# Half of the scale and shift sums on TensorE, wk's low part on VectorE, and another order around tiles 0 to 3

**Trace summary.** The page is one execution under the profiler, slowest core; times in us unless marked ns, Lnnn a source line. Parts: engine busy times, 40 slices in busy tenths (PEclk is TensorE's granted clock), DMA queues, the critical chain, the costliest instruction groups (busy, mean ns, idle before and its releaser), DMA issues.

```text
span 578.3 us, 10353 instructions; the slowest of 8 cores (572.8 to 578.3 us)
## 1 busy us (share of the span) xinstructions
PE 512.6 (89%) x3256; PEld 457.1 (79%) x3256; DVE 428.2 (74%) x612; ACT 332.7 (58%) x518; POOL 200.1 (35%) x155
## 2 busy tenths in 40 slices
PE   2349468999999999979889999999999999999995
PEld 1236246878787878758589999999999999999995
DVE  1898465889897989859798998666545568667865
ACT  4550645768585858593586725347666736434352
POOL 1453411464555545446692627396000000000000
PEclk9997759999999999998999989999999999999999
DMA  7992445434343433262223330652344647698501
GB/s 217 293 334 114 108 146 162 143 117 147 109 147 114 141 123 102 110 215 100 73 74 147 111 124 23 225 214 91 129 147 146 201 169 287 215 306 289 186 27 73
DMA packets 21271, 89.58 MB, mean 155 GB/s; under 512 B 3409, under 2 KB 3537, under 8 KB 15458
## 3 DMA queue, kind: packets, MB, share of 16 engines
q1 hardware_dynamic: 20354, 83.68, 42.8%
q0 software_dynamic: 576, 4.19, 2.1%
q10 hardware_dynamic: 288, 1.05, 0.5%
HBM read 87.87 MB, written 1.05 MB: 154 GB/s over the span
## 4 chain that ended last, share of the span: by engine, by line
PE 63%; DVE 15%; issue 8%; ACT 7%; DMA 3%; POOL 2%; DVEq 1%; ACTq 1%; SPq 0%; POOLq 0%
PE ps L711 12%; PE ps L713 12%; PE ps L712 12%; PE ps L689 3%; PE ps L691 3%; PE ps L690 3%; PE ps L635 3%; DVE w_lo L1509 3%; PE ps L636 3%; PE ps L637 3%; DMA xt<-xt 2%; DVE scale_out L1470 2%; PE ps L627 2%; PE ps L604 1%; PE ps L885 1%
## 5 line engine op out<-in xcount | busy, mean ns | idle before, releaser
L1509 DVE TENSOR_TENSOR w_lo<-stage,w_hi 128x1024 fp32r<-128x1024 f32 x82 | 111.2, 1374 | 47.3 <-ACT w_hi L1056 47.2
L1056 ACT ACTIVATE w_hi<-stage 128x1024 fp32r<-128x1024 f32 x82 | 85.4, 1056 | 93.7 <-PE ps L713 89.0
L2040 POOL TENSOR_TENSOR m_sum<-m_sum,m_part 128x512 f32<-128x512 f32 x56 | 75.2, 1357 | 109.0 <-ACT m_part L1068 108.8
L711 PE MATMUL ps<-h_own_hi,w_hi 128*128 128x256 f32 (+1 forms) x384 | 110.4, 288 | 1.8 <-DVE w_lo L1509 1.8
L712 PE MATMUL ps<-h_own_lo,w_hi 128*128 128x256 f32 (+1 forms) x384 | 109.0, 284 | 0.0
L713 PE MATMUL ps<-h_own_hi,w_lo 128*128 128x256 f32 (+1 forms) x384 | 108.8, 283 | 0.0
L711 PEld LDWEIGHTS ps<-h_own_hi,w_hi 128*128 128x128 f32 x384 | 73.1, 190 | 2.6 <-issue 2.4
L713 PEld LDWEIGHTS ps<-h_own_hi,w_lo 128*128 128x128 f32 x384 | 73.1, 190 | 0.0
L712 PEld LDWEIGHTS ps<-h_own_lo,w_hi 128*128 128x128 f32 x384 | 72.7, 189 | 0.3 <-issue 0.2
L635 PE MATMUL ps<-wk_hi,h 128*128 128x512 f32 x112 | 46.2, 413 | 15.9 <-POOL wk_lo L2022 15.9
L689 PE MATMUL ps<-kw_hi,xn_hi 128*128 128x512 f32 x112 | 45.9, 410 | 10.4 <-ACT m_part L1068 7.6
(11 more groups left out here) (268 smaller groups left out, 1373.7 us busy)
## 6 DMA issues: line engine op xcount, KB each, us to landing
stage<-chunks SPq DMA_DIRECT2D x41, 1024.0 KB, 5.1
xs<-xr SPq DMA_DIRECT2D x16, 512.0 KB, 4.8
xt<-xt SPq DMA_DIRECT2D x16, 512.0 KB, 5.9
xr_s<-xr SPq DMA_DIRECT2D x12, 512.0 KB, 4.2
scale_w<-ada_scale SPq DMA_DIRECT2D x8, 512.0 KB, 15.5
shift_w<-ada_shift SPq DMA_DIRECT2D x8, 512.0 KB, 15.1
gate_w<-ada_gate POOLq DMA_DIRECT2D x4, 1024.0 KB, 7.3
gk_in<-gk SPq DMA_DIRECT2D x9, 256.0 KB, 6.2
```

Of the source, the lines that this page charges most:

```text
L711: pe.matmul(bank, lhs[0], rhs[0], start=first, stop=False)
L1056: act.activation(w_hi[w_slot(n)][:, :, cols], stage[n % STAGES][:, :, cols], ACT.Copy).then_inc(chunk_hi, 1)
L1509: dve.tensor_tensor(w_lo[w_slot(n)][:, :, cols], stage[n % STAGES][:, :, cols], w_hi[w_slot(n)][:, :, cols].bitcast(F32), ALU.subtract).th ...
L2040: pool.tensor_tensor(m_sum[1][:, c, :], m_sum[1][:, c, :], m_part[n % 2][:, :], ALU.add).then_inc(m_bwd_added, 1)
```

**Old kernel.**

| | us |
|---|---|
| median of 3 runs | 579.54 |
| the profiled execution's own time | 579.86 |
| its span, slowest core (core 2) | 578.3 |
| spans of the 8 cores | 572.8 to 578.3 |
| TensorE busy | 512.6 (89%) |
| VectorE busy | 428.2 (74%) |
| ScalarE busy | 332.7 (58%) |
| GpSimd busy | 200.1 (35%) |
| TensorE busy from 0 to 97 us | 53.74 of 97.00 |
| TensorE busy from 97 to 400 us | 287.14 of 303.00 |
| TensorE busy from 400 to 578 us | 171.67 of 178.00 |

**Task.**

```python
ada = jax.nn.silu(c) @ w_ada[l] + b_ada[l]
shift, scale, gate = jnp.split(ada[:, None, :], 3, axis=-1)
h = rms_norm(x, g_pre[l]) * (1.0 + scale) + shift
proj = h @ w_in[l]          # k, q, v, lr_f, lr_b and the other parts
...
la_f = log_sigmoid(lr_f @ gk_up_fwd[l] + gk_bias_fwd[l]) / 16
# per 64 tokens: k * exp(decay to the end), times v, summed along the sequence
```

**Patch.**

- The even blocks of scale and shift are stored in another layout, and TensorE sums them: 8 fp32 matmuls with the block as weights and one column of silu(c) as the moving side, into one column of a bank. The odd blocks stay with VectorE.
- The low part of wk is made on VectorE, straight from wk; GpSimd's subtraction and ScalarE's scaled copy are gone.
- Tile 1's low-rank product and its logits get their own halves and bank, so they no longer wait for tile 0's.
- The lists of the engines are put in another order: rows of tiles 0 and 1 are split later, the sums of squares of tiles 2, 3 and 4 later, and the first four far products stand ahead of the norms of tiles 2 and 3.

```diff
 # TensorE
+            def ada_columns(w, k, loads):
+                n = k // 2
+                pe.wait_ge(ada_loaded[k], 16 * loads)
...
+                block = w[k].rearrange("p (a b) -> p a b", a=KT)
+                for j in range(KT):
+                    last = pe.matmul(ps[:, COLUMN_BANK[n % 2], 0:1], block[:, j, :], c_act[:, j:j + 1], start=(j == 0), stop=(j == KT - 1))
+                last.then_inc(ada_done, 1)
...
+            scale_columns(0)
             spread_rstd(0)
             spread_rstd(1)
+            scale_columns(2)
...
-            for k in range(KT):
+            both_keys(0)
+            scale_columns(4)
+            both_keys(1)
+            both_keys(2)
+            scale_columns(6)
+            for k in range(3, KT):
                 both_keys(k)
             low_rank(0)
-            for k in range(KT):
+            low_rank(1)
+            shift_columns(0)
+            shift_columns(2)
...
+            shift_columns(4)
...
+            shift_columns(6)
+            for k in range(4, KT):
                 low_rank_shift(k)
-                key_shift(k)
+            key_shift(4)
+            key_shift(5)
             gate_logits(0)
-            low_rank(1)
+            key_shift(6)
+            gate_logits(1)
+            key_shift(7)
             shift_keys(0)
             shift_keys(1)
-            gate_logits(1)
             suffix(0)
             suffix(1)
+            for n in range(2):
+                far_product(n)
             spread_rstd(2)
+            for n in range(2, 4):
+                far_product(n)
             spread_rstd(3)
             low_rank(2)
...
 # ScalarE
-                act.activation(wk_hi[:, k, :], wk_in[:, k, :], ACT.Copy, scale=h_scale[:, k:k + 1])
-                if k >= 2:
-                    act.wait_ge(wk_ready, k - 1)
-                act.activation(wk_scaled[k % 2][:, :], wk_in[:, k, :], ACT.Copy, scale=h_scale[:, k:k + 1]).then_inc(wk_hi_ready, 1)
+                act.activation(wk_hi[:, k, :], wk_in[:, k, :], ACT.Copy, scale=h_scale[:, k:k + 1]).then_inc(wk_hi_ready, 1)
...
             split_kw(0)
+            sum_squares(2)
             decay(1)
             split_kw(1)
+            sum_squares(3)
+            bwd_share(0)
+            bwd_share(1)
             split_h(2)
             split_gk(1)
-            sum_squares(4)
+            bwd_share(2)
+            bwd_share(3)
             low_rank_hi(2)
             split_h(3)
+            sum_squares(4)
             log_abs(2)
             log_exp(2)
             log_ln(2)
             sum_squares(5)
             log_hi(2)
             sum_squares(6)
...
 # VectorE
+                if k % 2 == 0:
+                    dve.wait_ge(ada_done, k // 2 + 1)
+                    dve.scalar_tensor_tensor(h_scale[:, k:k + 1], ps[:, COLUMN_BANK[k // 2 % 2], 0:1], vecs[:, V_GPRE + k:V_GPRE + k + 1],
+                                             scale_base[:, k:k + 1], ALU.mult, ALU.add).then_inc(scale_ready, 1)
+                    return
...
+            def split_wk(k):
+                dve.wait_ge(wk_hi_ready, k + 1)
+                dve.scalar_tensor_tensor(wk_lo[:, k, :], wk_in[:, k, :], h_scale[:, k:k + 1], wk_hi[:, k, :].bitcast(F32),
+                                         ALU.mult, ALU.subtract).then_inc(wk_ready, 1)
...
             diagonal(0)
+            scale_unit(1)
             norm_xt(0)
             diagonal(1)
+            scale_unit(2)
             norm_xt(1)
             split_h(0)
+            split_wk(0)
             split_h(1)
-            for k in range(1, 5):
-                scale_unit(k)
-            split_rows(0)
+            split_wk(1)
+            scale_unit(3)
+            split_wk(2)
...
             inverse_rms(1)
             diagonal(2)
-            decay_keys(1)
+            fwd_share(0)
             norm_xt(2)
-            split_kw(1)
+            fwd_share(1)
             diagonal(3)
             split_h(2)
+            fwd_share(2)
             split_gk(1)
             norm_xt(3)
+            fwd_share(3)
```

More of the change, by code:

```diff
@@ L248, in build_program @@
     scale_out = nc.alloc_sbuf_tensor_at("scale_out", [P, D], BF16, offset=pair_place[1]).ap()
-    wk_scaled = [nc.alloc_sbuf_tensor_at(f"wk_scaled{i}", [P, DK], F32, offset=at).ap() for i, (_, at) in enumerate(la_place)]
     assert acc_place[1][1] == acc_place[0][1] + 4 * DK
@@ L330, in build_program @@
     vecs_loaded, shift_ready = sem("vecs_loaded"), sem("shift_ready")
-    c_spread = sem("c_spread")
+    c_spread, ada_done = sem("c_spread"), sem("ada_done")
     ada_loaded = [sem(f"ada_loaded{k}") for k in range(KT)]
@@ L404, in rows_of, with lr_at, logits_bank, units_done @@
         return xs if t in (0, FAR - 1) else xr
+    def lr_at(t):
+        return 2 * P if t == 1 else 0
+    def logits_bank(t):
+        return M_BANK[1] if t == 1 else Z_BANK
+    def units_done(k):
+        return sum(1 + j % 2 for j in range(k + 1))
+    COLUMN_BANK = (S_BANK, M_BANK[1])
     WLR_PIECES = (slice(0, 6), slice(6, KT))
@@ L423, in m_before @@
         b = (it - 3) // 2
-        return range(0) if it < 3 else range(KT * b + 2, KT * b + 4) if it % 2 else range(KT * b + 6, KT * b + KT)
+        return range(0) if it < 4 else range(KT * b + 2, KT * b + 4) if it % 2 else range(KT * b + 6, KT * b + KT)
     def m_behind(it):
         b = (it - 2) // 2
+        if it == 2:
+            return range(4)
         return range(0) if not 2 <= it <= FAR + 1 else range(KT * b + 4, KT * b + 6) if it % 2 else range(KT * b, KT * b + 2)
@@ L471, in load_shift @@
             def load_shift(k):
-                sp.wait_ge(scale_ready, 2 * k + 2)
+                sp.wait_ge(scale_ready, 1 + units_done(k))
                 sp.dma_start(shift_w[k][:, :], shift_d[k]).then_inc(ada_loaded[k], 16)
@@ L592, in spread_c, with scale_columns, shift_columns @@
                     pe.matmul(ps[:, K_BANK[j]], ones[0:1, :], c_row[0:1, 512 * j:512 * j + 512], start=True, stop=True).then_inc(c_spread, 1)
+            def ada_columns(w, k, loads):
+                n = k // 2
+                pe.wait_ge(ada_loaded[k], 16 * loads)
+                if w is scale_w and k == 0:
+                    pe.wait_ge(consts_round, 1)
+                elif w is scale_w and n >= 2:
+                    pe.wait_ge(scale_ready, 1 + units_done(k - 4))
+                elif w is shift_w and n < 2:
+                    pe.wait_ge(scale_ready, 1 + units_done(KT - 4 + k))
+                elif w is shift_w:
+                    pe.wait_ge(shift_ready, units_done(k - 4))
+                block = w[k].rearrange("p (a b) -> p a b", a=KT)
+                for j in range(KT):
+                    last = pe.matmul(ps[:, COLUMN_BANK[n % 2], 0:1], block[:, j, :], c_act[:, j:j + 1], start=(j == 0), stop=(j == KT - 1))
+                last.then_inc(ada_done, 1)
+            def scale_columns(k):
+                ada_columns(scale_w, k, 1)
+            def shift_columns(k):
+                ada_columns(shift_w, k, 2)
             def low_rank_shift(k):
-                pe.wait_ge(shift_ready, 2 * k + 2)
+                pe.wait_ge(shift_ready, units_done(k))
                 if k == 0:
@@ L620, in low_rank @@
                 pe.wait_ge(h_ready, t + 1)
-                if t >= 1:
+                if t >= 2:
                     pe.wait_ge(lr_ready, t)
-                halves = ps[:, R_BANK, 0:2 * P].rearrange("p (a b) -> p a b", a=2)
+                halves = ps[:, R_BANK, lr_at(t):lr_at(t) + 2 * P].rearrange("p (a b) -> p a b", a=2)
                 for k in range(KT):
                     if t == 0:
-                        pe.wait_ge(wlr_ready, 2 if k < WLR_PIECES[1].start else 3)
+                        pe.wait_ge(wlr_ready, 1 if k < WLR_PIECES[1].start else 2)
                     last = pe.matmul(halves, wlr[:, k, :], h_both[t % 2][:, :, k, :], start=(k == 0), stop=(k == KT - 1))
@@ L654, in gate_logits @@
                 pe.wait_ge(gk_ready, t // 2 + 1)
-                pe.wait_ge(xt_normed, t + 2 if t >= 2 else 2)
-                pe.matmul(ps[:, Z_BANK], lr_split[:, :], gk_split[:, :], start=True, stop=True).then_inc(z_done, 1)
+                if t == 1:
+                    pe.wait_ge(shift_ready, units_done(KT - 1))
+                else:
+                    pe.wait_ge(xt_normed, t + 2)
+                pe.matmul(ps[:, logits_bank(t)], lr_split[:, :], gk_split[:, :], start=True, stop=True).then_inc(z_done, 1)
             def suffix(t):
@@ L697, in own_low_rank @@
                 pe.wait_ge(lr_ready, FAR)
-                pe.wait_ge(wlr_ready, 1)
+                pe.wait_ge(wlr_ready, 3)
                 for k in range(KT):
@@ L762, in both_keys @@
                 keys_of(1, range(k, k + 1))
-            for k in range(KT):
+            both_keys(0)
[4 more added lines that the diff above has]
+            for k in range(3, KT):
                 both_keys(k)
             low_rank(0)
-            for k in range(KT):
+            low_rank(1)
+            shift_columns(0)
```

(118 more changed lines are left out.)

5 lines of the change are left out of this document (2 added, 3 removed).

**Forecast.** VectorE's order was taken to bound 23 to 46 us; of about 12 us gained at the first logits much is given back, leaving tile 3's logits about 4.5 us sooner. Predicted 575.0 us, 569.5 to 579.5.

**Effect.** Slower: a run takes 6.4% more time than it did.

The changed kernel takes 615.99 us (median of 4 runs, 614.4 to 619.76) against 579.50 us: a ratio of 1.064, 95% interval 1.058 to 1.070. The forecast was 575.0 us.

The account below looks back on a forecast made before the run.

Parts of the forecast that it names:

- what is lost ahead of the dense part would reach the end: After the first 100 us TensorE is nearly always busy, so gains or losses ahead of it should reach the end.
- The way to a slower kernel that I named: Serial loads slip another 8 us as far products hold back tile 2's and 3's norms: 583 us; slower 0.13.
- The prediction took shift sums off VectorE: Ahead of the first logits: four shift sums leave VectorE, while shift blocks can't come sooner, DMA being full to 46 us.
- The keys end about 7 us sooner: Stretch 23 to 46 us: 6.4 us out of VectorE, 5.1 us in, GpSimd's 1.48 us off the path.
- VectorE bounded the stretch: From 23 to 46 us VectorE's order sets the time, busy 21.99 of 23.00 us.
- The low part itself: Eight low parts of wk put on VectorE before 46 us, half-sized, an estimated 5.1 us.
- The stops ahead of the norms: VectorE stops for scale blocks 1 and 2 ahead of the first norms, some 5 us, with slack to absorb them.
- The first logits near 51 us: Tile 0's logits come near 51 us instead of 60.35, as four shift sums leave VectorE.
- A bank of its own for tile 1's logits: Tile 1's logits follow tile 0's after 1.5 us instead of 4.25; about 12 us are gained there.
- What is given back: Later sums of squares delay chained loads: tile 2's norm some 3 us sooner, not 12; tile 3's logits about 4.5 us.

**Why the prediction was wrong.**

I had forecast 575.0 us, 569.5 to 579.5, with 0.78 on faster; it is 616.0 us. In its undisturbed time (the slowest core with a mean granted clock of 0.95 or more, median of the runs) it is 603.2 against 578.6 us, 24.6 us slower. That what is lost ahead of the dense part would reach the end was right: core 2 was 21.8 us late at tile 3's logits and 25.1 us at the end. The way to a slower kernel that I named, 583 us because loads slip behind far products at the low clock, has some 4 us in it and not the largest cause.

**The main cause is the column sums on TensorE, above all the four of shift.** The prediction took shift sums off VectorE and entered nothing for them on TensorE. With all eight taken back alone, the undisturbed time went from 603.2 to 593.5 us, 9.7 of the 24.6 us; put into a kernel otherwise close to the old one, they made it 11.2 us slower (582.0 to 593.2 us). With the four of shift alone taken back it was 594.9 us: 8.3 us are theirs. A sum is eight fp32 matmuls with 128 columns of weights and one moving column, in the trace 16 matmuls of 109 ns at the high clock and 204 ns at the low one: 1.7 to 3.3 us, where VectorE's instruction takes 1.22 to 1.28 us. A recorded matmul with 512 moving columns takes 0.47 us in the shift products of the kernel before, at the high clock, so one with a single column still costs nearly a quarter of that. I read this as the price of loading the weights; no run varied it. The Trainium skill, in "TensorE: Matmul & The Clock Gate", section "LDWEIGHTS (loading the stationary operand)", counts a weight load by its columns, an estimated 107 ns for 128. The 109 ns from one matmul to the next at the high clock agree with it; the 204 ns at the low clock are nearly twice as much, and the trace records 187 to 338 ns for one weight load of these sums, overlapped with its neighbours. There the measurement decides.

**The clock was low around them.** From 52 to 71 us TensorE was busy without a gap on core 2, but its granted clock was at the low one of its two levels (0.50) from about 58.4 to 61.8 us, right behind the first two shift sums, and again from about 65.3 us. The shift products of two blocks, which take 1.9 us at the high clock (0.94 us each in the kernel before), took 3.45 us there. In the kernel that differs by the column sums alone the clock was 0.58 from 52 to 56 us against 1.00 without them, with more busy time, not less. How much of the 9.7 us is the clock and how much the sums' own time was not separated.

**"The keys end about 7 us sooner": not so, and on most cores wrong in sign.** They ended 4.2 us later on core 2 (52.61 against 48.45 us), between 1.3 us sooner and 5.1 us later over the eight cores. The terms that I named don't make 7 us either: sums and row splits taken out (6.4 us), low parts of wk put in (5.1 us) and GpSimd's 1.48 us off the path are 2.8 us. That VectorE bounded the stretch was right: it was busy 21.99 of 23.00 us. But relief of it ends where it waits: after the change it was busy 12.59 us and stopped 8.4 us for three sums of TensorE. Two of these sums took TensorE over 3 us each, and, by the length of its products, it was at the low level until 41.1 us, where before it had been at the high one by 27.8 us. With the column sums, the new order and VectorE's stops ahead of the norms all taken back, and VectorE still making wk's low part, the keys did end sooner, by 3.2 us on core 2 (1.3 to 4.8 us over the cores). The low part itself was priced a little low: eight of 0.64 us estimated, 0.75 us measured.

**The stops ahead of the norms: seen, under-sized, and nearly harmless alone.** VectorE now waits for scale blocks 1 and 2 before the norms of tiles 0 and 1; I gave this 5 us with slack to absorb it. Tile 1's norm came 10.6 us later; 4.34 us of the wait went to TensorE's sum of block 2, 3.44 us to the load of block 1. Moving both stops behind the norms gave 1.8 us only, about as much as runs differ; TensorE was then the limit (busy 20.73 of 23.00 us).

**"The first logits near 51 us": 75.0 us measured.** This is the step that failed most. From the end of the keys to tile 0's logits core 2 took 22.4 us where it had taken 11.9 us: 8.5 us of column sums, with nothing entered for them, and slower products behind them. Even with all sums back on VectorE the logits came at 63.5 us. There the two row splits (the low parts of the normed rows of tiles 0 and 1), 1.28 us each, stand among the shift sums; I had taken them out of the stretch before the keys and not put them in again behind it.

**A bank of its own for tile 1's logits gave 1.2 us, not 2.75.** Tile 1's logits came 3.03 us after tile 0's on core 2, where it had been 4.25 us, for a shift product and ScalarE's and VectorE's split of the low-rank result still stand between them.

**What is given back was right in its mechanism.** I expected the later sums of squares to take 9 us of a gain of 12 ahead of tile 2's norm, which was to start 3 us sooner; it started 20.9 us later. From tile 0's logits to tile 2's norm core 2 took 21.7 us against 15.5 us, so 6.2 us were lost, and putting back the old order of sums of squares and far products brought 6.3 us at the end. The term was a little too large; what it was to be taken from did not exist.

Together, by the undisturbed time: column sums 9.7, order 6.3, stops 1.8, another 3.4 us that only the three together bring back, and 3.4 us in what stayed changed: 24.6 us. Where those last 3.4 us come from is open; the row splits among the shift sums and two key products moved ahead of the logits both show in the trace, and neither was tried alone. The remaining 12 us of the median are those of cores at a mean clock near 0.91. All runs of the changed kernel had them, five of six with the shift sums alone taken back, three of four with the old order, one of four with the norms first, one of six with all three taken back, and three of the last seven of the kernel before. None of four had them with all eight sums taken back, and none of four with the column sums as nearly the only change. What brings them stays open.

**What to carry to other kernels.**

Work that leaves a full engine lands on another: price it there by a row of the same shape, at both clocks, and ask whether the receiver is on the path at that moment. A sum of a 128 by 1024 block by one moving column took TensorE 1.7 us at the high clock and 3.3 us at the low one, against 1.3 us on VectorE. The four that stood between its last product and the result that all wait for cost 8.3 us of the kernel's time, the four ahead of the keys and among them 1.4 us. When a stage is bound by one engine's list, relief ends at the next dependence: walk the new lists in order, every wait in its new place, before adding up gains.

**What was not expected of the hardware.**

TensorE's granted clock fell while the engine was busy in all of the time: to the low level from 58.4 to 61.8 us and again from 65.3 us in the changed kernel, and from 52.6 us on, right behind two column sums, in the kernel with little else changed. It also stayed low, by the length of the products, through 9 us without a gap (32.0 to 41.1 us). Single-column matmuls stood just ahead each time or in between; that they are the reason was not tried, and with sums, order and norms all taken back the clock fell as well, at 57.7 us. A busy share of 100% was thus no sign that the high clock would come or be kept.

In the profiled run of the changed kernel cores 0 and 1 had a granted clock of 0.81 in each 20 us from 140 to 280 us, with TensorE busy in all of it, while cores 2 and 3 of the same die had 1.00 there, busy 16.4 to 20.0 of 20 us. The first two ended at 607.8 and 612.9 us, the other two at 603.4 and 603.6 us.
